# One layer of a hybrid DeltaNet / neighbourhood-attention backbone: a head's first products moved into the strip of the head before, a third buffer for rounded weights, and the spreading of rows by two fp32r products

**Trace summary.** How to read it: one execution, slowest core, us unless ns; L and a number is a source line. 1 busy time by engine, 2 the same in 40 slices (tenths; PEclk the granted TensorE clock), 3 DMA queues, 4 the chain that set the end, 5 groups by cost and what they waited for, 6 DMA issues and landing times.

```text
span 1336.8 us, 25932 instructions
## 1 busy us (share of the span) xinstructions
PE 1309.7 (98%) x9818; PEld 1221.2 (91%) x9818; DVE 954.3 (71%) x2212; ACT 700.6 (52%) x1578; POOL 171.3 (13%) x161
## 2 busy tenths in 40 slices
PE   6999999999999999999999999999999999999998
PEld 4798899999999989999997888999999999999998
DVE  5666766767676776767536566757999788987995
ACT  4463645456373645546356554437564355534643
POOL 1002020200102020100122220000102300041022
PEclk7999999999999999999999999999999999999999
DMA  9653533323233333314517223622232233233223
GB/s 315 213 141 95 160 100 117 89 82 112 86 113 100 117 94 113 100 31 120 155 54 230 72 70 109 208 63 64 64 95 79 80 96 95 64 95 95 74 62 104
DMA packets 207860, 144.59 MB, mean 108 GB/s; under 512 B 9471, under 2 KB 197159, under 8 KB 207607
## 3 DMA queue, kind: packets, MB, share of 16 engines
q1 hardware_dynamic: 207447, 142.79, 36.4%
q10 hardware_dynamic: 288, 0.13, 0.0%
HBM read 126.73 MB, written 17.99 MB: 108 GB/s over the span
## 4 chain that ended last, share of the span: by engine, by line
PE 85%; DVE 9%; issue 3%; ACT 2%; DMA 1%; SPq 1%; POOL 0%; DVEq 0%; POOLq 0%; ACTq 0%
PE ps L1282 31%; PE ps L1850 22%; PE ps L1604 8%; PE ps L1736 2%; PE ps L1537 2%; PE ps L1477 2%; PE ps L1256 2%; PE ps L1471 1%; PE ps L1449 1%; PE ps L1544 1%; PE ps L1704 1%; PE ps L1556 1%; PE ps L1555 1%; PE ps L1690 1%; PE ps L1645 1%
## 5 line engine op out<-in xcount | busy, mean ns | idle before, releaser
L1282 PE MATMUL ps<-hT_r,WAH_r 128*128 128x320 f32 x912 | 226.4, 329 | 1.3 <-DVE P6c L2831 0.4
L1282 PE MATMUL ps<-xT_r,WAH_r 128*128 128x320 f32 x912 | 208.0, 309 | 0.0
L1282 PEld LDWEIGHTS ps<-hT_r,WAH_r 128*128 128x128 f32 x912 | 147.6, 189 | 19.1 <-issue 14.4
L1282 PEld LDWEIGHTS ps<-xT_r,WAH_r 128*128 128x128 f32 x912 | 153.4, 189 | 0.0
L1850 PE MATMUL ps<-d_part_r,W_r 128*128 128x320 f32 x660 | 136.9, 310 | 1.5 <-DVE xT L3269 1.0
L1282 PE MATMUL ps<-hT_r,W_r 128*128 128x320 f32 x592 | 134.6, 310 | 0.0
L1850 PEld LDWEIGHTS ps<-d_part_r,W_r 128*128 128x128 f32 x660 | 107.5, 188 | 2.9 <-DVE xT L3269 2.2
L1850 PE MATMUL ps<-t_big_r,W_r 128*128 128x320 f32 x380 | 107.5, 310 | 1.4 <-DVE c L3245 1.4
L1850 PE MATMUL ps<-b_part,W_r 128*128 128x320 f32 x456 | 101.2, 309 | 0.0
L1282 PEld LDWEIGHTS ps<-hT_r,W_r 128*128 128x128 f32 x592 | 99.6, 190 | 0.1
L1850 PE MATMUL ps<-t_small_r,W_r 128*128 128x320 f32 x304 | 93.9, 309 | 0.0
(11 more groups left out here) (459 smaller groups left out, 3276.3 us busy)
## 6 DMA issues: line engine op xcount, KB each, us to landing
oT<-in_ffn_w SPq DMA_DIRECT2D x44, 512.0 KB, 5.2
W<-in_w_in SPq DMA_DIRECT2D x36, 512.0 KB, 4.6
WAH<-in_w_ada SPq DMA_DIRECT2D x16, 1024.0 KB, 6.9
naT<-in_w_in SPq DMA_DIRECT2D x24, 512.0 KB, 4.3
ext_dram<-naT SPq DMA_DIRECT2D x28, 320.0 KB, 4.2
oT<-in_ffn_w SPq DMA_DIRECT2D x32, 256.0 KB, 3.8
tA<-ext_dram SPq DMA_DIRECT2D x16, 320.0 KB, 4.0
GCB<-gc_dram SPq DMA_DIRECT2D x7, 640.0 KB, 4.3
```

Of the source, the lines that this page charges most:

```text
L1282: m = e.matmul(ps[:, bank + b, 0:n], w[:, k, :], x[:, k, a:a + n], start=k == 0 and i == 0, stop=k == KD - 1 and i == 2, skip_group_check= ...
```

**Starting point.**

- median of three runs: 1338.67 us
- the profiled execution, its own time: 1338.55 us
- its span, first to last instruction: 1336.8 us
- mean granted TensorE clock: 0.993 of 2.4 GHz
- PE busy: 1309.7 us (98%)
- DVE busy: 954.3 us (71%)
- ACT busy: 700.6 us (52%)
- POOL busy: 171.3 us (13%)
- the heads, 70.7 to 690 us: about 76.7 us a head

**Task.**

```
h   = rmsnorm(x) * (1 + scale1) + shift1
u   = h @ w_in                         # q, k, v, z of 8 heads, attention q k v, gates
q,k,v = silu(short_conv(u));  q, k = l2norm(q), l2norm(k)
# gated delta rule, both directions, chunks of 64, per head:
lmat = strict_tril((k*beta) @ k.T * decay)
tinv = inverse(lmat + I)               # unit triangular
u_, w = tinv @ (v*beta),  tinv @ (k*beta*exp(gc))
scan: v_new = u_ - w @ S;  o = (q*exp(gc)) @ S + (q @ k.T * decay) @ v_new;  S = S*gl + kd.T @ v_new
o_dn = rmsnorm(o_f + o_b) * silu(z)
x = x + gate1 * ((sig(gA)*(o_dn @ w_pa) + sig(gB)*(o_na @ w_pb)) @ w_out)
x = x + gate2 * swiglu(rmsnorm(x)*(1+scale2)+shift2)
```

**Modification.**

1. PE: the five products "kq" of the next head and then "turn o" stand after the fifth block of strip 2, not after the eighth, with their waits ("own squares", "silu z", "o normed") in front of them. Two of the eight blocks of the next head's first strip come before "turn k v", six after it.
2. ACT: the copy "kq" of the next head stands right behind "norm", before the output of strip 2. `hi 7` moves to the start of the last scan step, `hi 1` behind "L diag".
3. A third buffer `WH`; the strips take the three in turn.
4. DVE: `lo 7` moves before "own squares"; "X one" behind "V".
5. R: `L16` is split into a rounded part and the rest (two more DVE operations, "L16 big" and "L16 small"), "V" is built for both parts (ten operations, each of twice the columns, output fp32r), and PE multiplies `sixteen`, an fp32r copy of the constant made once, with both and adds them in PSUM: ranges of 512, 168, 344 and 336 columns, two products each.
6. The turned rows `across` lie in `zs`, not in `V`.

The diff, its core:

```diff
@@ -42,7 +42,7 @@
 ROW_GROUP = 3
-CELLS = 9 * 15
+CELLS = 9 * 15 + 1
@@ -123,17 +123,18 @@
         names += [f"av {s} {d}" for d in "fb"]
-    return names + ["norm", "turn o"]
+    return names + ["norm", "kq", "turn o"]
...
-    names = ["kq", "hi 1", "L32", "L diag", "hi 2", "L pairs", "kd", "hi 2 late", "P4", "hi 3", "ada half", "Y4", "hi 4", "P5 wide", "P5", "Y5 wide", "Y5", "ada rows", "hi 5", "P6", "hi z", "decay", "Y6"]
+    names = ["kq", "L32", "L diag", "hi 1", "hi 2", "L pairs", "kd", "hi 2 late", "P4", "hi 3", "ada half", "Y4", "hi 4", "P5 wide", "P5", "Y5 wide", "Y5", "ada rows", "hi 5", "P6", "hi z", "decay", "Y6"]
...
+        names += ["hi 7"] if s == NT - 1 else []
...
-    return names + ["silu q", "silu k", "square", "silu z", "silu v", "o square", "o norm", "norm", "hi 7"]
+    return names + ["silu q", "silu k", "square", "silu z", "silu v", "o square", "o norm", "norm"]
@@ -176,7 +177,7 @@
         names += [f"conv {n}" for n in CONV_AT[s][1]]
-    return names + ["o sum", "o scaled", "prm", "own squares", "squares", "1/o norm", "o normed", "lo 7", "1/norm", "beta", "bk", "-beta", "o out"]
+    return names + ["o sum", "o scaled", "prm", "lo 7", "own squares", "squares", "1/o norm", "o normed", "1/norm", "beta", "bk", "-beta", "o out"]
@@ -634,7 +635,7 @@
         sqkq = sb("sqkq", [P, NT, 2, P], dn)
-        V = sb("V", [P, U, CELLS], dn)
+        V_r = sb("V_r", [P, 2, U, CELLS], dn, F32R)
@@ -656,9 +657,10 @@
         Yc = sb("Yc", [P, U, 32], dn)
-        across = V[:, :, :].rearrange("p u c -> p (u c)")[:, 0:3 * P].rearrange("p (r c) -> p r c", r=3)
+        across = zs[:, 0:3 * P].rearrange("p (r c) -> p r c", r=3)
...
+        L16s_r = Pc_r[:, :, :].rearrange("p u c -> p (u c)").rearrange("p (d s c) -> p d s c", d=2, s=2)
@@ -673,6 +675,8 @@
         heads_rows = sb("heads_rows", [P, 4 * P], dn)
+        sixteen = sb("sixteen", [P, P], dn, F32R)
+        WH.append(sb("WH_more", [P, KD, P], dn, F32R)[:, :, :])
@@ -714,9 +718,13 @@
-        def big_of(part, kind, odd):
...
-            return WH[(STRIPS[part].index(kind) + odd) % 2]
+        def first_of(h):
...
+            return (len(STRIPS["first"]) + (h - 1) * len(STRIPS["mid"]) if h else 0) % len(WH)
...
+        def big_of(part, kind, at):
...
+            return WH[(STRIPS[part].index(kind) + at) % len(WH)]
@@ -1375,10 +1383,13 @@
-            pe_dn.pass_to("kq")
-            pe_dn.settle(e)
...
-            def head(h, part, odd=0):
+            def products(h):
...
+                for t in range(NT):
+                    m = e.matmul(ps[:, 5 + t // 2, (t % 2) * 256:(t % 2) * 256 + 256], kq[:, t, 0, :], kq[:, t, :, :], start=True, stop=True, skip_group_check=True)
+                pe_dn.done(m, "kq")
...
+            def head(h, part):
@@ -1410,9 +1421,7 @@
                     elif kind == order[0]:
-                        if kind == "q" or not more:
-                            e.wait_ge(e_out, h * NE + 1)
-                        else:
+                        if part == "first":
@@ -1442,17 +1451,15 @@
                     wait(act_dn, "norm", h - 1)
-                else:
-                    wait(dve_dn, "own squares", h - 1)
-                wait(dve_dn, f"o {NT - 1} b", h - 1)
-                for t in range(NT):
-                    m = e.matmul(ps[:, 5 + t // 2, (t % 2) * 256:(t % 2) * 256 + 256], kq[:, t, 0, :], kq[:, t, :, :], start=True, stop=True, skip_group_check=True)
-                pe_dn.done(m, "kq")
+                    wait(dve_dn, f"o {NT - 1} b", h - 1)
+                    products(h)
+                    pe_dn.pass_to("turn k v")
+                    e.wait_ge(raw["q"], 2)
+                wait(dve_dn, "o out", h - 1)
+                if part != "first":
+                    filler(fill, 2)
+                    e.wait_ge(e_out, h * NE + 1)
...
-                if part == "first":
-                    e.wait_ge(raw["q"], 2)
-                else:
-                    e.wait_ge(e_out, h * NE + 1)
@@ -1460,15 +1467,15 @@
                 pe_dn.done(m, "turn k v")
-                wait(dve_dn, "o out", h - 1)
-                filler(fill, KD)
+                filler(fill, KD if part == "first" else KD - 2)
...
-                cells = V[:, :, :].rearrange("p u c -> p (u c)")
-                for b in range(3):
-                    n = min(512, U * CELLS - b * 512)
-                    m = e.matmul(ps[:, 5 + b, 0:n], sq_c[:, SIXTEEN, :], cells[:, b * 512:b * 512 + n], start=True, stop=True, skip_group_check=True)
+                half = NT * CELLS
+                for lo, hi in ((0, 512), (512, half), (half, 1024), (1024, 2 * half)):
+                    for s in range(2):
+                        cells = V_r[:, lo // half, s * NT:(s + 1) * NT, :].rearrange("p u c -> p (u c)")[:, lo % half:hi - lo // half * half]
+                        m = e.matmul(ps[:, 5 + lo // 512, lo % 512:lo % 512 + hi - lo], sixteen[:, :], cells, start=s == 0, stop=s == 1, skip_group_check=True)
@@ -1557,6 +1564,15 @@
+                def turn_o():
...
+                    wait(act_dn, "silu z")
+                    wait(dve_dn, "o normed")
+                    for t in range(NT):
+                        dst = ps[:, 0, t * P:(t + 1) * P] if t < CT else ps[:, 1, 0:P]
+                        m = e.transpose(dst, osum[:, t, :], IDN)
+                    pe_dn.done(m, "turn o")
@@ -1569,6 +1585,11 @@
                     strip_mm((NE if more else NE_LAST) - 1, k, 2)
+                    if more and k == KD // 2:
+                        wait(dve_dn, "own squares")
+                        wait(dve_dn, f"o {NT - 1} b")
+                        products(h + 1)
+                        turn_o()
@@ -1581,16 +1602,12 @@
                     pe_na.done(m, "sums c 0")
-                wait(act_dn, "silu z")
-                wait(dve_dn, "o normed")
-                for t in range(NT):
-                    dst = ps[:, 0, t * P:(t + 1) * P] if t < CT else ps[:, 1, 0:P]
-                    m = e.transpose(dst, osum[:, t, :], IDN)
-                pe_dn.done(m, "turn o")
+                if not more:
+                    turn_o()
...
-                head(h, "mid", (h - 1) % 2)
+                head(h, "mid")
@@ -2076,13 +2093,20 @@
             e.wait_ge(ba_act, 5)
-            act_dn.pass_to("kq")
-            act_dn.settle(e)
...
-            def head(h, part, odd=0):
+            def products_out(h):
...
+                e.wait_ge(pe_dn.sem, pe_dn.value(h - 1, "kq"))
+                e.wait_ge(pool_dn.sem, pool_dn.value(h - 1, "A"))
+                for b in range(3):
+                    n = 2 if b < 2 else 1
+                    m = e.activation(kqs[:, 2 * b:2 * b + n, :, :], ps[:, 5 + b, 0:n * 256].rearrange("p (t w c) -> p t w c", t=n, w=2), ACT.Copy)
+                act_dn.done(m, "kq")
...
+            def head(h, part):
@@ -2096,18 +2120,11 @@
                     src = raw_of(part, kind) if kind is not None else W[:, slot["q"], :, :]
-                    dst = big_of(part, kind, odd) if kind is not None else WH[(len(STRIPS[part]) + odd) % 2]
+                    dst = big_of(part, kind, first_of(h)) if kind is not None else WH[first_of(h + 1)]
...
-                wait(pe_dn, "kq")
-                wait(pool_dn, "A", h - 1)
-                for b in range(3):
-                    n = 2 if b < 2 else 1
-                    m = e.activation(kqs[:, 2 * b:2 * b + n, :, :], ps[:, 5 + b, 0:n * 256].rearrange("p (t w c) -> p t w c", t=n, w=2), ACT.Copy)
-                act_dn.done(m, "kq")
-                big("1")
-                if not more:
-                    e.preload_act_table_set("exp_and_others")
+                if part == "first":
+                    products_out(h)
@@ -2115,6 +2132,9 @@
                 act_dn.done(m, "L diag")
+                big("1")
+                if not more:
+                    e.preload_act_table_set("exp_and_others")
@@ -2182,6 +2202,10 @@
                         e.preload_act_table_set("silu_and_others")
+                        if more:
+                            big("7")
+                        else:
+                            act_dn.leave_out("hi 7")
@@ -2239,7 +2263,7 @@
                     norm(h)
-                    big("7")
+                    products_out(h + 1)
@@ -2665,6 +2689,7 @@
             e.wait_ge(ld_ba, 16 * 8)
+            e.tensor_copy(sixteen[:, :], sq_c[:, SIXTEEN, :])
@@ -2802,15 +2826,22 @@
                 wait(dve_dn, "L16")
-                cells = V[:, :, :].rearrange("p u c -> p (u c)")
+                exact = L16.rearrange("p (d c) -> p d c", d=2)
+                done(e.tensor_copy(L16s_r[:, :, 0, :], exact), "L16 big")
+                wait(dve_dn, "L16 big")
+                done(e.tensor_tensor(L16s_r[:, :, 1, :], exact, L16s_r[:, :, 0, :], ALU.subtract), "L16 small")
+                wait(dve_dn, "L16 small")
+                if part == "first":
+                    e.memset(V_r[:, :, :, CELLS - 1:CELLS].bitcast(F32), 0.0)
...
```

(20 more changed lines are left out.)

**After the run.** New time over old: 0.994, so faster.

The changed kernel takes 1330.37 us (median of 4 runs, 1329.86 to 1331.72), the kernel before 1338.97 (4 runs). The ratio is 0.994, 95% interval [0.9925, 0.9954]: 6 to 10 us faster, more than the 0.2% that can be told from no change. A second set of five runs gave 1330.71 against 1338.39, ratio 0.9943 [0.993, 0.9955]. The forecast was 1331.2.

A forecast was written before the change was run, and what follows sets the result against it. PE's pace was taken to bound the kernel. Seven heads x (1.36 saved at R - 0.08 for a break) = 8.96, less 1.5 in the first head: 7.4 us, so 1331.2 beside the median; range 1329.4 to 1335.4.

The forecast's parts named there:

- What bounds the kernel: Whole kernel: it goes at PE's pace; DVE or ACT work counts only where it would make PE wait.
- R: Product R in each head: 1.29 us as eight fp32r products instead of 2.65, saving 1.36 a head, 1.01 at least.
- the narrow pair: R's two products of 168 columns: taken at 0.11 us each, bounds 0.083 to 0.28.
- the rival with slow narrow products: In R: the 168 wide pair goes at four cycles a column, R 1.64 us, 1333.6 in all; chance 0.12.
- One more break: PE leaves the dense stream once more a head, behind the fifth block: 0.08 us a head, bounds 0 and 0.3.
- the 3.73 us for the columns alone: Turn o, kq and turn k v: their columns need 3.73 of 3.81 us, so leaving the stream costs 0.08.
- V in time: Before R: L starts 3.0 us earlier, V ends at 392.35, PE is due at 393.46; 1.1 us left, no wait.
- What is late next: Behind R: DVE's pairs wait 0.3 us instead of 0.69; 0.7 stays between X3 and P4, 0.25 before strip 0.
- The rival that gives the saving back there: Between R and P4: semaphores add half a microsecond on thin slacks, 3.5 us come back, 1334.7; chance 0.13.
- The first head: No earlier head, so L comes no earlier and DVE sets the pace: 1.4 us later, 1.5 with a break.
- The slower rival: Before R: V late, by slower writes (1339.5) or L at its old time (1343.7); chance 0.09 over both prices.
- 1.8 - 1.28: Slower rival's price with L at its old time: R starts 1.8 us later, less 1.28 saved, 0.5 a head longer.

The follow-up runs named there:

- the sixteen products: Changed kernel with R in sixteen fp32r products of 168 or 172 columns instead of eight of 168 to 512; 1334.08 us, ratio 0.9967.
- The move alone: The change without the fp32r products: V and R plain float32 as before, "X one" again in front of V; 1336.09 us, ratio 0.9984.
- The delays: Changed kernel with L16 small done three or eight times instead of once in heads 1 to 7; 1331.33 us and 1344.02 us.
- the fp32r products alone: Kernel before with split L16, wider V, eight fp32r products and "X one" behind V, nothing else moved; 1353.76 us, ratio 1.012.
- the repeated run: The changed kernel once more, unaltered, beside runs of the kernel before on the same chip; 1330.71 us.
- The long delay: Changed kernel with L16 small done eight times instead of once in heads 1 to 7, 2.5 us more before V; 1344.02 us, ratio 1.0038.

**Why the prediction was right.**

**What bounds the kernel.** Right. PE waits for nothing in heads 1 to 7, and the time follows its work: 8.45 us from the heads' distances, 8.6 between the medians. That the two agree within 0.15 is partly luck, since an opening alone varies by more.

**R.** The size was right: 1.29 us forecast, 1.30 measured, the saving of the group 2.65 - 1.30 = 1.35 for 1.36. So was the choice of 0.11 us for the narrow pair, which the sixteen products bear out with 0.112; the rival with slow narrow products (1333.6) is out. What the prediction got wrong is whose saving it is. It called all of it R's and the wait in it small. The move alone shows R at 2.27, so 0.97 us is the shorter product and 0.38 the wait for V, which the move removes. "It removes no wait, PE had none", said of the third buffer, holds for PE but misses that without it the move would bring a printed wait of 0.28 us, which costs 0.52 a head at R.

**One more break.** Wrong: 0.08 us a head forecast, nothing measured (3.81 us in two breaks as in one). The step that failed is the 3.73 us for the columns alone. It took 0.107 us for a transpose and 0.213 for half a float32 product; the rows show 0.110 (ten in 1.10, 384.92 to 386.02) and 0.216 (ten in 2.16, 377.82 to 379.98). Fifteen and ten of these are 3.81, and nothing is left for leaving the stream. A head saves 1.40 us instead of 1.28: 0.08 for the break, and some 0.05 that are not in the group of R and have no explanation (0.03 if the one head of 76.83 is left out). Seven times that, with 0.15 in the first head, is 1.0 of the 1.2 us by which the change did better than forecast.

**V in time.** Right but for one step. Kq's copy began 2.36 us behind kq's start (377.82 to 380.18), L 3.8 us behind it where the prediction has 3.9; V's ten operations take 3.59 us for 2.19 + 1.47 = 3.66, L16 big and small 0.28 and 0.36 with their gaps for 0.27 and 0.34. The step that failed is the 0.31 us taken off for moving "X one" behind V. From the start of "L32" to the end of "L16" it was 1.74 us before (389.69 to 391.43, with "X one" in it) and is 1.73 now (384.39 to 386.12, without it): DVE waits 0.33 us there for ACT's part of "L32", which "X one" had covered. So V ends 8.70 us behind L's start for 6.68, 2.02 later and not 1.77. The slack hid this: V has 0.94 us in hand, 1.1 forecast. "O normed" came 0.18 us before turn o, the very number. The delays bracket the slack: 0.7 us more costs 0.03 a head, 2.5 us costs 1.88.

**What is late next.** Right: the pairs wait 0.29 us for R (0.3 forecast), X3 ends at 402.64 and P4 begins at 403.23, 0.6 us apart for 0.7. The rival that gives the saving back there did not come.

**The first head.** 1.35 us for 1.5. It can be 2.0 when the clock falls behind its wait, which the prediction had not reckoned with.

**The slower rival.** It stands behind the point named: V late by more than the slack. With the fp32r products alone, where L keeps its old time, it was priced at 0.5 us a head and 1343.7; the run took 1353.76. The price failed in three places; the sign was right. First, "1.8 - 1.28" takes the saving of 1.36, counted from 393.46, off a delay counted from 393.76, and so takes the 0.3 us wait for V off twice: R from 395.5 and 1.29 long ends at 396.8, 0.7 behind the old 396.11. Second, "X one" (0.27). Third, and most of it, a wait of 2.17 us lets the clock fall in four heads of seven, 1.54 us each time, 6.2 in all.

**What to carry to other kernels.**

A product made cheaper on the matrix engine by more work on the vector engine has to be paid for with lead: here the same edit alone is 15 us slower, and with the operand 3 us earlier 8 us faster. Price a wait of the busy engine from the moment at which it would be free by its pace, add 0.25 us (from the operand's end to the first product 0.16, in the group's own rows 0.08), and for one of about 2 us reckon with the half clock behind it. An operation moved out of a chain shortens it only where it did not cover a wait. A first or last round that has no neighbour to borrow from is best left in its old form.

**What the runs showed of the hardware.**

- Waits of 1.57 to 1.59 us (seven in one profile) left the clock at 2.4 GHz. Behind the waits of 1.96 to 2.03 us in the first head it fell in three profiles of seven (of the changed kernel in one and not in the other); behind 2.17 us in four heads of seven. When it fell it stayed at 1.2 GHz for some 3.5 us. It cost 1.54 us in the later heads and 0.66 in the first head of the repeated run.
- fp32r products of 168 and 172 columns hold PE for 0.112 us each, wider ones for their columns plus 0.01 to 0.015 (0.147 us at 320).
- V at 393.62, 0.16 us after PE was free (393.46), cost PE 0.38 us: these 0.16, 0.14 from V's end to R's first product (393.76), and 0.08 in R's own rows (2.50 for 2.42). The long delay has the same: V ends at 397.92, 1.59 behind PE's 396.33, R starts at 398.07, and R's group is 1.82 longer.
- Leaving the dense stream once more, for float32 products of 128 and 256 columns, cost nothing that the rows show: 3.81 us in two breaks as in one.
